# Early weight loads, a shared-out evacuation and a token-by-token last pass in a hybrid SSD / FFN block

**Trace summary.** The page is one execution under the profiler, slowest core; times in us unless marked ns, Lnnn a source line. Parts: engine busy times, 40 slices in busy tenths (PEclk is TensorE's granted clock), DMA queues, the critical chain, the costliest instruction groups (busy, mean ns, idle before and its releaser), DMA issues.

```text
span 1334.3 us, 18151 instructions; the slowest of 8 cores (1323.8 to 1334.3 us)
## 1 busy us (share of the span) xinstructions
PE 1097.3 (82%) x5972; PEld 544.2 (41%) x5972; DVE 452.4 (34%) x808; ACT 397.4 (30%) x791; POOL 265.8 (20%) x298
## 2 busy tenths in 40 slices
PE   1389999989984489999908766999999879999991
PEld 1244554444453345555403332444443334444340
DVE  3243223222315866665605651221201331221105
ACT  3252222211134545555516662111101221111103
POOL 5021000011004556556510001111111101120110
PEclk8599999999986555555559887999999879999996
DMA  9867344346510000000062315746544746554543
GB/s 206 137 127 112 71 80 48 41 70 80 66 44 25 1 1 1 1 1 1 1 111 79 92 51 66 93 64 87 72 64 62 143 95 88 71 69 68 78 56 126
DMA packets 101583, 91.70 MB, mean 69 GB/s; under 512 B 20632, under 2 KB 90904, under 8 KB 101368
## 3 DMA queue, kind: packets, MB, share of 16 engines
q0 software_dynamic: 90240, 55.63, 33.2%
q1 hardware_dynamic: 11256, 34.93, 8.3%
HBM read 137.39 MB, written 8.78 MB: 110 GB/s over the span
## 4 chain that ended last, share of the span: by engine, by line
PE 68%; DMA 10%; DVE 8%; ACT 6%; issue 5%; POOL 1%; DVEq 0%; ACTq 0%; SPq 0%; POOLq 0%
PE ps L1025 11%; PE ps L1018 11%; PE ps L1044 11%; PE ps L719 8%; PE ps L743 5%; DMA arena<-w_in 4%; DMA arena<-w_ada 4%; PE ps L705 3%; PE ps L892 3%; PE ps L984 3%; PE ps L891 3%; PE ps L917 2%; DMA arena<-w_out 2%; DVE arena L1455 1%; DVE arena L1462 1%
## 5 line engine op out<-in xcount | busy, mean ns | idle before, releaser
L1018 PE MATMUL ps<-arena 128*128 128x512 bf16 x704 | 171.4, 387 | 27.4 <-DMA arena<-w_gate 12.2
L1025 PE MATMUL ps<-arena 128*128 128x512 bf16 x704 | 168.2, 382 | 0.4 <-DMA arena<-w_up 0.4
L1044 PE MATMUL ps<-arena 128*128 128x512 bf16 x704 | 159.5, 386 | 6.7 <-DVE arena L1584 5.7
L719 PE MATMUL ps<-arena 128*128 128x512 bf16 (+3 forms) x664 | 145.0, 365 | 10.6 <-DMA arena<-w_in 7.1
L1578 DVE TENSOR_TENSOR arena<-arena,ps 128x512 bf16<-128x512 bf16 x88 | 60.5, 688 | 254.0 <-PE ps L1025 253.5
L1258 ACT ACTIVATE arena<-ps 128x512 bf16<-128x512 f32 x88 | 52.4, 597 | 243.7 <-PE ps L1018 243.7
L1018 PEld LDWEIGHTS ps<-arena 128*128 128x128 bf16 x704 | 69.6, 99 | 113.8 <-issue 33.8
L1044 PEld LDWEIGHTS ps<-arena 128*128 128x128 bf16 x704 | 69.7, 99 | 96.2 <-issue 18.2
L1025 PEld LDWEIGHTS ps<-arena 128*128 128x128 bf16 x704 | 69.4, 99 | 86.1 <-issue 4.8
L743 PE MATMUL ps<-arena 128*128 128x512 bf16 x392 | 97.2, 387 | 6.0 <-DVE arena L1376 6.0
L1102 ACT ACTIVATE arena<-ps,arena 128x512 bf16<-128x512 f32 (+1 forms) x70 | 45.1, 645 | 175.7 <-PE ps L743 138.5
(11 more groups left out here) (173 smaller groups left out, 1388.8 us busy)
## 6 DMA issues: line engine op xcount, KB each, us to landing
arena<-x SPq DMA_DIRECT2D x32, 512.0 KB, 4.7
arena<-w_ada POOLq DMA_DIRECT2D x12, 1024.0 KB, 12.0
arena<-w_gate POOLq DMA_DIRECT2D x22, 512.0 KB, 5.8
arena<-w_up POOLq DMA_DIRECT2D x22, 512.0 KB, 7.6
arena<-w_down POOLq DMA_DIRECT2D x44, 256.0 KB, 4.0
out<-arena SPq DMA_DIRECT2D x16, 512.0 KB, 2.6
arena<-w_in POOLq DMA_DIRECT2D x16, 256.0 KB, 10.7
arena<-dftc SPq DMA_DIRECT2D x8, 256.0 KB, 4.9
```

The costliest lines, as they stand in the source:

```text
L719: ins = pe.matmul(PB(pa)[0:wc, 0:ntok], lhsT=w[:, k, 0:wc], rhs=rhs, start=(k == 0), stop=(k == 7))
L1018: ins = pe.matmul(PB(gb), lhsT=wgs[n % 2][:, k, fi * 128:(fi + 1) * 128], rhs=h2T[:, k, tok0:tok0 + 512], start=(k == 0), stop=(k == 7))
L1025: ins = pe.matmul(PB(ub), lhsT=wus[n % 2][:, k, fi * 128:(fi + 1) * 128], rhs=h2T[:, k, tok0:tok0 + 512], start=(k == 0), stop=(k == 7))
L1044: ins = pe.matmul(PB(t), lhsT=hT[:, fc, t * 128:(t + 1) * 128], rhs=wds[n % 4][:, fc % 2, :], start=(fc == 0), stop=(fc == NFC - 1))
```

**Starting point.**

| quantity | value |
|---|---|
| median of 3 runs | 1335.49 us (1335.37 to 1380.41) |
| the profiled execution's own time | 1335.87 us |
| its span on the slowest core, core 7 | 1334.3 us (cores: 1323.8 to 1334.3) |
| PE busy, share of the span | 1097.3 us, 82% |
| DVE / ACT / POOL busy | 452.4 / 397.4 / 265.8 us |
| chain that ended last: PE / DMA / DVE / ACT | 68% / 10% / 8% / 6% |

**Task.**

```python
hx  = modulate(rms_norm(x, g_pre_mix[l]), sm_x, cm_x)
...                       # input projection, Fourier mix, bidirectional SSD scan
x = x + gm_x * rms_norm(mixer_output(uf_x, z_x, xs_x, y_x, d_skip[l], g_ssd[l], w_out[l]), g_post_mix[l])
hx2 = modulate(rms_norm(x, g_pre_ffn[l]), sf_x, cf_x)
x = x + gf_x * rms_norm(swiglu(hx2, w_gate[l], w_up[l], w_down[l]), g_post_ffn[l])

def swiglu(h, w_gate, w_up, w_down):
    return (jax.nn.silu(h @ w_gate) * (h @ w_up)) @ w_down
```

**Patch.**

1. `w_out`'s buffer moves up by two chunks of `x_tok`, and its load moves from the start of mix into the scan, at `cc` = 14 in POOL's loop. The mirrored rows stay at the start of mix, with a semaphore of their own that PE waits for at tile 8.
2. The first gate and up weights get buffers outside the region that mix uses, and are loaded at the start of mix instead of at the start of the FFN.
3. Between the halves of the FFN only tiles 0 to 3 are squared and moved at once. Tiles 4 to 7 and all eight finishing steps are set between the silus and products of the second half's first four blocks. The reciprocal root goes from ACT (Ln, Exp) and DVE (the sum) to three small POOL operations (`pool_drs`).
4. The second half's last down pass goes tile by tile: 22 matmuls into bank t, then the next tile. All its weights (`wd2`, eleven loads) are fetched ahead, during the second half's gate and up blocks, into dead buffers; four output buffers instead of three.

The core of the diff:

```diff
-        MG1 = Arena(arena, off_xbcX, base=off_r1)
+        MG1 = Arena(arena, off_xbcX, base=off_r1 + 2 * 768 * 2)
...
+        wg_a = MG.alloc([8, 256], BF16)
+        wu_a = MG.alloc([8, 256], BF16)
...
+        wgs = [wg_a, MH.alloc([8, 256], BF16)]
+        wus = [wu_a, MH.alloc([8, 256], BF16)]
+        outs = [xt2[0], xt2[1], MG.alloc([D], F32), MH.alloc([D], F32)]
+        wd2 = [h2T[:, t, 0:1024].rearrange("p (a b) -> p a b", a=2) for t in range(8)]
+        wd2 += [MH.alloc([2, 512], BF16) for _ in range(2)]
+        wd2 += [G1.bitcast(BF16)[:, 0:1024].rearrange("p (a b) -> p a b", a=2)]
...
+                if cc == 14:
+                    pool.wait_ge(*ymm.at(12, 3))
+                    pool.dma_start(out=wout, in_=wout_d.rearrange("(k p) n -> p k n", p=128)).then_inc(*wo_ld.landed())
...
+        def pool_gate_up(pool, n):
+            fp = n % 11
+            if n >= 2:
+                pool.wait_ge(*up.at((n - 2) // 11, (n - 2) % 11 * 2 + 1, 1))
+            pool.dma_start(out=wgs[n % 2], in_=wg_v[:, :, fp * 256:(fp + 1) * 256]).then_inc(*wg_ld[n % 2].landed(n))
+            pool.dma_start(out=wus[n % 2], in_=wu_v[:, :, fp * 256:(fp + 1) * 256]).then_inc(*wu_ld[n % 2].landed(n))
+        def wd_rows(fp, nh):
+            return wd_d[fp * 256:(fp + 1) * 256, nh * 512:(nh + 1) * 512].rearrange("(a p) n -> p a n", p=128)
+        def pool_down(pool, n):
+            if n >= 4:
+                pool.wait_ge(*down.at(n - 4))
+            pool.dma_start(out=wds[n % 4], in_=wd_rows(n % 11, n // 11 % 2)).then_inc(*wd_ld[n % 4].landed(n))
+        def pool_drs(pool, hh, t):
+            i = hh * 8 + t
+            pool.wait_ge(*dsq.at(hh, 1, t))
+            pool.tensor_tensor(out=ssc[:, i, 2:3], in0=ssc[:, i, 0:1], in1=ssc[:, i, 1:2], op=ALU.add).then_inc(*drs.inc("sum", i))
+            pool.wait_ge(*drs.at("sum", i))
+            pool.tensor_scalar(out=ssc[:, i, 2:3], in0=ssc[:, i, 2:3], scalar1=1.0 / D, scalar2=EPS, op0=ALU.mult,
+                               op1=ALU.add).then_inc(*drs.inc("mean", i))
+            pool.wait_ge(*drs.at("mean", i))
+            pool.tensor_tensor(out=ssc[:, i, 3:4], in0=ssc[:, i, 2:3], in1=half_neg, op=ALU.pow).then_inc(*drs.inc(i))
         def pool_ffn(pool):
+            for n in range(1, 11):
+                pool_gate_up(pool, n)
+            for n in range(22):
+                pool_down(pool, n)
+            pool_gate_up(pool, 11)
+            pool_gate_up(pool, 12)
+            for t in range(8):
+                pool_drs(pool, 0, t)
+            for n in range(13, 22):
+                pool_gate_up(pool, n)
+                if n == 17:
+                    pool.wait_ge(*outv.at(7))
+                if n >= 17:
+                    for fp in (2 * n - 34, 2 * n - 33):
+                        pool.dma_start(out=wd2[fp], in_=wd_rows(fp, 1)).then_inc(*wd2_ld.landed(fp))
+            pool.dma_start(out=wd2[10], in_=wd_rows(10, 1)).then_inc(*wd2_ld.landed(10))
+            for n in range(22, 33):
+                pool_down(pool, n)
+            for t in range(8):
+                pool_drs(pool, 1, t)
...
-            pool.dma_start(out=woutr, in_=woutr_d.rearrange("(k p) n -> p k n", p=128)).then_inc(*wo_ld.landed("mirror"))
-            pool.dma_start(out=wout, in_=wout_d.rearrange("(k p) n -> p k n", p=128)).then_inc(*wo_ld.landed())
+            pool.dma_start(out=woutr, in_=woutr_d.rearrange("(k p) n -> p k n", p=128)).then_inc(*wor_ld.landed())
+            pool_gate_up(pool, 0)
...
+            if i == 8:
+                pe.wait_ge(*wor_ld.at())
...
+                pe_down(pe, hh, 0)
+                if hh == 0:
+                    pe_down(pe, hh, 1)
+                else:
+                    pe_down_last(pe)
...
+        def pe_down_last(pe):
+            for t in range(8):
+                pe.wait_ge(*dsq.at(1, 0, t))
+                pe.wait_ge(*dfirst.at(1, t))
+                for fc in range(NFC):
+                    if t == 0 and fc % 2 == 0:
+                        pe.wait_ge(*wd2_ld.at(fc // 2))
+                    ins = pe.matmul(PB(t), lhsT=hT[:, fc, t * 128:(t + 1) * 128], rhs=wd2[fc // 2][:, fc % 2, :],
+                                    start=(fc == 0), stop=(fc == NFC - 1))
+                ins.then_inc(*down.inc("bank", 1, 1, t))
...
+                        if hh == 1 and fc < 2:
+                            act_dsq(act, 0, 1, 4 + 2 * fc + tg)
-                        if nh == 1:
-                            act.wait_ge(*dss.at(i))
-                            act_rstd(act, ssc[:, i, 3:4], ssc[:, i, 2:3], D, drs, i)
+                for t in range(8):
+                    act_dsq(act, hh, 0, t)
+                for t in range(4 if hh == 0 else 8):
+                    act_dsq(act, hh, 1, t)
...
+        def dve_second(dve, hh, t):
+            i = hh * 8 + t
+            dve.wait_ge(*dsq.at(hh, 1, t))
+            if i >= 4:
+                dve.wait_ge(*out_st[i % 4].at(i - 4))
+            dve.tensor_tensor(out=outs[i % 4][:, 512:1024], in0=PB(t), in1=G2[:, 512:1024], op=ALU.mult).then_inc(*dsecond.inc(hh, t))
+
+        def dve_final(dve, hh, t):
+            i = hh * 8 + t
+            ot = outs[i % 4]
+            tq = h2T[:, t, hh * 1024:(hh + 1) * 1024].bitcast(F32)
+            dve.wait_ge(*drs.at(i))
+            dve.wait_ge(*dsecond.at(hh, t))
+            dve.scalar_tensor_tensor(out=ot[:, 512:1024], in0=ot[:, 512:1024], scalar=ssc[:, i, 3:4], in1=xres[:, i, 512:1024],
+                                     op0=ALU.mult, op1=ALU.add)
+            dve.scalar_tensor_tensor(out=ot[:, 0:512], in0=tq, scalar=ssc[:, i, 3:4], in1=xres[:, i, 0:512],
+                                     op0=ALU.mult, op1=ALU.add).then_inc(*outv.inc(i))
...
+                        t = 2 * fc + tg
+                        if hh == 1 and t < 8:
+                            if t >= 4:
+                                dve_second(dve, 0, t)
+                            dve_final(dve, 0, t)
...
+                for t in range(4 if hh == 0 else 8):
+                    dve_second(dve, hh, t)
+                    if hh == 1:
+                        dve_final(dve, hh, t)
```

More of the change, by code:

```diff
@@ L260, in build @@
         junkg = MG1.alloc([D], BF16)
+        junkg2 = MG1.alloc([D], BF16)
         MG = Arena(arena, ARENA, base=off_uT)
@@ new lines, in pe_ffn, with pe_down @@
+                pe_down(pe, hh, 0)
[3 more added lines that the diff above has]
+                    pe_down_last(pe)
+        def pe_down(pe, hh, nh):
+            for fc in range(NFC):
+                n = (hh * 2 + nh) * 11 + fc // 2
+                pe.wait_ge(*wd_ld[n % 4].at(n))
+                for t in range(8):
+                    if nh == 0 and t % 4 == 0:
+                        pe.wait_ge(*hid.at(hh, fc, t // 4))
+                    if fc == 0:
+                        if nh == 0 and t < 4:
+                            pe.wait_ge(*hid.at(hh, NFC - 1, t // 2))
+                        elif nh == 0 and hh > 0:
+                            pe.wait_ge(*dsq.at(0, 1, t))
+                            pe.wait_ge(*dsecond.at(0, t))
+                        elif nh == 1:
+                            pe.wait_ge(*dsq.at(hh, 0, t))
+                            pe.wait_ge(*dfirst.at(hh, t))
+                    ins = pe.matmul(PB(t), lhsT=hT[:, fc, t * 128:(t + 1) * 128], rhs=wds[n % 4][:, fc % 2, :],
+                                    start=(fc == 0), stop=(fc == NFC - 1))
+                    if fc == NFC - 1 and t < 7:
+                        ins.then_inc(*down.inc("bank", hh, nh, t))
+                if fc % 2 == 1:
+                    ins.then_inc(*down.inc(n))
+            down.counts["bank", hh, nh, 7] = down.n
@@ L1247, in act_mix, with act_dsq @@
                                        bias=sfcol[:, j, 0:1], scale=a2col[:, j, 0:1]).then_inc(*h2_a.inc(g4, j))
+        def act_dsq(act, hh, nh, t):
+            i = hh * 8 + t
+            act.wait_ge(*down.at("bank", hh, nh, t))
+            if dsq.n > 0:
+                act.wait_ge(dsq.sem, dsq.n)
+            act.activation(out=junkh, in_=PB(t), func=AF.Square, accum_out=ssc[:, i, nh:nh + 1]).then_inc(*dsq.inc(hh, nh, t))
         def act_ffn(act):
```

88 lines of the change are left out of this document (12 added, 76 removed).

**Predicted.** PE bounds the kernel (chain for 68% of the span), through stalls and half-rate running; 22.2 - 1.6 + 8.6 + 19.3 + 6.0 + 20.4 = 74.9 us off 1334.3 gives 1259.4, forecast as 1261, range 1254 to 1275.

**Effect.** The kernel now needs 5.7% less time.

The changed kernel takes 1257.12 us (median of 4 runs, 1255.97 to 1262.44) where the one before took 1335.43 in the same rounds: a ratio of 0.943, 95% interval 0.9392 to 0.9468. The forecast was 1261, range 1254 to 1275. The profiled execution took 1256.92 us; its span is 1255.3 us, on core 0 (the eight cores: 1248.6 to 1255.3). In some executions of either kernel the cores of one die showed a lower granted clock and took 25 us or more longer; the ratios leave them out, the medians don't, so where the two differ I go by the ratio and by the profiled execution.

What follows compares the result with a forecast made beforehand.

Steps and rivals of the forecast that it cites:

- `w_out` in the scan: Start of mix: PE's first `w_out` product at 676.9 instead of 699.02, 22.2 us less; issue hidden in POOL's idle time.
- hold-up of DVE: At the barrier: DVE's `w_out` scaling slowed beside POOL's three load issues, costed 1.6 us, between nothing and 2.6.
- sign of being wrong: At the barrier: DVE's scaling stretched beyond 2.5 us would show the forecast wrong.
- First gate and up weights: Mix to FFN: PE starts at 805.46 instead of 814.08, 8.6 us less, with the half-rate start kept.
- Between the halves: Second half's start: PE begins block 1's second group at 1062.8 instead of 1082.06, 19.3 us less.
- pacing by DVE: Rival, second half: DVE's in-order work makes eight groups 4.9 instead of 3.45 us, 11.6 us more, 1273; chance 0.10.
- the clock: Rival, second half: shorter pauses leave PE at half rate, 152 us more, 1413; chance 0.02.
- Load 13, costed at nothing: Second half's start: gate/up load behind POOL's eight roots; needs 8.5 of 13.8 us, 5.3 us of cover.
- the stalls only move: Rival: PE starts earlier but waits elsewhere (x, load 1, load 13); some 0.04 (1275 to 1309), all 0.04 (1309 and more).
- The last pass: Second half's last down pass: one unbroken run ending at 1301.0 instead of 1306.99, 6.0 us less; its loads cost nothing.
- the end: Behind PE's last matmul: 6.9 us to the span's end instead of 27.3, 20.4 us less.

Runs made afterwards that it cites:

- E1: Changed kernel with the load of `w_out` back behind the barrier, at the start of mix; 1283.53 us, ratio 0.9599.
- E2: Changed kernel with the first gate and up loads back behind mix, at the start of the FFN; 1268.66 us, ratio 0.9498.
- E9: Changed kernel with DVE's six scalings of `w_out` moved to the end of its own scan loop; 1258.72 us, ratio 0.9422.
- E5: Changed kernel with POOL's load 13 issued ahead of the roots of tiles 6 and 7; 1260.22 us for the profiled execution.
- E6: Changed kernel with the stores of the first half's eight tiles cut to 64 of 1024 columns; 1256.19 us, one run.
- E4: Changed kernel with the last down pass in its old loop order and loads, roots still on POOL; 1279.95 us, ratio 0.9588.
- E3: Changed kernel with all eight first-half tiles finished between the halves again, roots still on POOL; 1270.46 us, ratio 0.9513.
- E8: Changed kernel with the roots on ACT (Ln, Exp), still spread, POOL keeping only the sum; ratio 0.9464, 1261.62 us profiled.

**Why the prediction held, and where it didn't.**

- **`w_out` in the scan** was right: 21.7 us, 20.6 forecast (22.2 less 1.6). The issue hid in POOL's idle time as said, and x was no next wait.
- **The hold-up of DVE** was mis-sized: 0.40 us instead of 1.6. E1 (2.47 us, no issue beside it), E2 (2.57, one) and the changed kernel (2.87, three) rise with the issues, so the mechanism was right; but I took its size from the longest of 98 short operations without asking what ran beside it. The Trainium skill ("SBUF — State Buffer", "Who interferes with whom") has DVE and GpSimd take turns on a shared port pair. For issues the trace disagrees with turns for a whole issue, 0.40 of some 3 us; beside a computing POOL it agrees better: in E9 one scaling took 1.86 us instead of 0.47 next to a POOL product of 1.74. The row I took, 1.822 us, was of that kind: it ran from 11.1 to 12.9 us in the kernel before, beside POOL's own computing (L425 at 11.11, L453 at 11.57) and no issue. And 2.87 us is over the 2.5 that I had named as a sign of being wrong.
- **First gate and up weights**: 8.9 us, 8.6 forecast; E2 takes 8.0 of it back. The half-rate start stayed, as I kept it.
- **Between the halves**: by the second group of block 1 PE is 19.4 us earlier, 19.3 forecast, at the full clock. The rivals of pacing by DVE and of the clock fell: PE waits for no product of `hT` in these groups, and the window from 1030 to 1055 us has 1.00. The eight pauses between the first half's passes did pull it down once, to 0.62 from 979 to 983 us. This agrees with what the Trainium skill has in "TensorE: Matmul & The Clock Gate" ("A second HAM failure mode: psum-queue depth-cycling"), that repeated short pauses pull the clock down; a single gap of 1.05 us didn't. The dense stretch of the earlier trace rows, which I set against it, has no pauses and so could not speak to it.
- **Load 13, costed at nothing, is the step that failed.** I named a cover of 5.3 us and the roots ahead of it, and took 7.6 us to landing from the page, the median over all loads. I hadn't counted that spreading the tails puts stores of 512 KB beside this very load: `w_up` landed in 11.1 to 14.4 us, and on core 0 it was wanted 13.6 us behind its issue (1047.45 - 1033.81); PE waited 1.0 us on two cores. E5 shows that the roots weren't it, E6 that the stores were. That is the rival "the stalls only move", at a small price here and at 4.4 us of half 2 in E9's slowest core.
- **The last pass and the end**: the run took 38.15 us, where from the pass's first matmul on it was 1306.99 - 1262.93 = 44.06: 5.9 us, 6.0 forecast; the end 6.7 us, 6.9 forecast. E4 takes 5.0 and 13.4 us of them back. The loads of the last pass cost nothing, as said.

The stages give 75.6 us where the sum was 74.9. That they agree so well is in part luck: the scaling, costed 1.2 us too high, covers the 1.3 us that the stretch with load 13 lost. The other 3.3 us of the distance between the spans are the front of the two executions.

**What to carry to other kernels.**

When work is spread under a dense stretch, list the transfers that it now starts there and cost the loads in that stretch beside them, not by their median on the page. A short wait that breaks a dense run of TensorE can be worth more than its own length: 7.3 us came back for waits of 4.15, as matmuls that stand alone lose their overlap and the run behind the pauses began at a lower clock. Look at the granted clock behind the waits, and not only in them. Where executions differ by several us ahead of the change, compare the stages behind it core by core.

**What the runs showed of the hardware that I had not expected.**

- A 512 KB weight load on POOL's queue, 7.6 us to landing in the median over the whole kernel before, took up to 14.4 us beside stores of 512 KB every 3.45 us on SP's queue, and 15.9 in E9. With stores of 32 KB (E6) it took 7.6 to 9.9.
- After a wait of 1.00 us for weights PE went on at full rate (1.89 us for 8 matmuls); after one of 2.54 us it needed 2.81 and 2.70 us for the next two eights, and half 2 grew by 4.4 us.
- Eight pauses of at most 0.8 us one after the other (3.1 us in all, one matmul between two) left the clock up while they lasted, at 0.38 us for each of these matmuls, and brought it to 0.62 from 979 to 983 us, in the dense run behind them. In E4 (core 5) the matmul ahead of the last such pause took 0.58 us already.
- POOL and DVE stretch each other in both directions: an issue of POOL took 1.09 us beside DVE's scaling instead of 0.88, and a root's step 0.65 instead of 0.19 beside DVE's multiply-adds (E3).
- ACT took its table loads, 2 x 1.28 us per root, under 3.45 us groups at a cost to PE of 1.4 us in the median (E8), `w_up`'s late load apart.
